# Pooling's running sums on GpSimd, linear attention two quarter blocks later behind its decays, selection spread, gated heads split early

### What does this kernel compute?

```python
def second_block(x, norm_g, w_in, ...):
    h = rmsnorm(x, norm_g[l])
    p = einsum('btd,dc->btc', h, w_in[l])
    gq, gk, gv, gz, ggate, dq, dk, dv, dgate, qi, ki, wi, pu, pgate = split_cols(p)
    glog = log_sigmoid(einsum('btr,rc->btc', gz, gla_gate_w2[l]) + gla_gate_b[l]) / 16
    y_gla = rmsnorm(gla_mixer(gq, gk, gv, glog), gla_norm_g[l]) * silu(ggate)
    y_dsa = dsa_mixer(dq, dk, dv, qi, ki, wi, rel_bias) * silu(dgate)
    y_pool = pool_mixer(pu, pool_w[l], pool_scale[l]) * silu(pgate)
    x = x + einsum('btc,cd->btd', concatenate([y_gla, y_dsa, y_pool]), w_out[l])
    return rmsnorm(x, final_norm_g)

def gla_mixer(q, k, v, glog):            # per head, chunks of 64
    b = cumsum(glog); qe = q * exp(b) * 48 ** -0.5; ke = k * exp(-b); kd = k * exp(b_last - b)
    o = tril(qe @ ke.T) @ v + qe @ S     # S <- exp(b_last) * S + kd.T @ v from chunk to chunk

def dsa_mixer(...):                      # score = sum_h w_h * relu(q_idx_h @ k_idx); 128 best visible keys
    p = softmax(q @ k[idx].T * 64 ** -0.5 + bias); o = p @ v[idx]

def pool_mixer(u, pool_w, pool_scale):   # w in (2, 4, 8, 16), one per group
    pooled = (sum of the last w tokens of u) / min(pos + 1, w) - u
    return (pooled @ pool_w) * pool_scale
```

### Which lines change?

GpSimd computes the pooling differences (`pool_diff`) with the tiles of the indexer's queries and keys as scratch, and VectorE no longer does. The parts of linear attention behind the decayed keys move two quarters later on all engines; the decays and the decayed keys stay. The three `select` calls are put at s = 63, 64 and 66 in place of all at 63. The first four tiles of the output product's right side are split between s = 99 and 106 into tiles of their own, in place of s = 112 and 113, and the final rows get a tile of their own. The mixing product of pooling and its eviction move from 34 and 36 to 40 and 42, and from 75 and 77 to 83 and 85.

```diff
+        yg_hi = sb("yg_hi", [P, GH, T], F32R, ph)
+        yg_lo = sb("yg_lo", [P, GH, T], F32R, ph)
...
         def y_pair(k):
 
+            if k < GH:
+                return yg_hi[:, k, :], yg_lo[:, k, :]
             return (h_hi[:, k, :], h_lo[:, k, :]) if k < KD else (y8_hi[:, :], y8_lo[:, :])
 
         def y_source(m):
@@ -1818,13 +1826,14 @@
         def y_made(eng, m):
 
             if m < GH:
-                eng.wait_ge(gl_O, m + 1)
+                eng.wait_ge(gl_O, GH)
+                eng.wait_ge(pl_d, 2)
             else:
                 eng.wait_ge(y_t, M2 + m - GH + 1)
 
         def y_act(act, line, m):
             y_made(act, m)
-            if m == 0:
+            if m == GH:
                 act.wait_ge(used, FIRST["OUT"])
             r = GV if m < GH else P
...
+        Y_AT = LAST - 13
+
         OUT_AT = {1: (0, (0, 1)), 3: (0, (2, 3)), 5: (1, (0, 1)), 7: (1, (2, 3))}
+
+        def pool_mean(t):
+
+            return work[:, 4, :] if t == 0 else tmp[:, 3, :]
+
+        def pool_diff(pool, line, t):
+            g = nc.gpsimd
+            u, mean = z["pu"][:, t, :], pool_mean(t)
+            pool.wait_ge(epi_free, evicted("pu", t))
+            if t == 0:
+                pool.wait_ge(small_in, 16 * 9)
+            else:
+                pool.wait_ge(gl_e, 2)
+            src, size, sums = u, 1, []
+            for level in range(2 if t == 0 else 4):
+                dst = z["ki" if level % 2 else "qi"][:, :]
+                line.settle()
+                line(g.tensor_copy(dst[:, 0:size], src[:, 0:size]))
+                line(g.tensor_tensor(dst[:, size:T], src[:, size:T], src[:, 0:T - size], ALU.add))
+                src, size = dst, 2 * size
+                sums.append((dst, size))
+            line.settle()
+            for r in range(2):
+                s_w, w = sums[-2 + r]
+                p = slice(64 * r, 64 * r + 64)
+                line(g.tensor_scalar(mean[p, 16:T], s_w[p, 16:T], 1.0 / w, None, ALU.mult))
+                line(g.tensor_tensor(mean[p, 0:16], s_w[p, 0:16], poolc[p, t, :], ALU.mult))
+            line.settle()
+            line(g.tensor_tensor(mean, mean, u, ALU.subtract), pl_d)
...
+            pool_diff(pool, line, 0)
             pool.wait_ge(bias_out2, 16 * DH)
...
                 line(g.memset(am[0:64, :, 64:P], 0.0), gl_m)
+            pool_diff(pool, line, 1)
             for h in range(TOEP, DH):
...
-                if s == 34:
+                if s == 40:
                     pool_mix(0)
-                if s == DSA_AT + 7:
+                if s == DSA_AT + 15:
                     pool_mix(1)
                 for t in range(2):
                     at = s - GLA_AT[t]
-                    if at == 3:
+                    if at == 5:
                         keys_turn(t)
-                    elif at in (4, 7):
-                        gla_scores(2 * t + (at == 7))
-                    elif at == 5:
+                    elif at in (6, 9):
+                        gla_scores(2 * t + (at == 9))
+                    elif at == 7:
                         state_in(t)
-                    elif at in (9, 12):
-                        gla_out(2 * t + (at == 12))
                     elif at in (11, 14):
-                        gla_sum(2 * t + (at == 14))
+                        gla_out(2 * t + (at == 14))
+                    elif at in (13, 16):
+                        gla_sum(2 * t + (at == 16))
...
-                    if kind == "dv":
-                        act.wait_ge(pl_d, 2)
...
-                else:
-                    act.wait_ge(pl_d, 1)
...
-                    elif at == 4:
+                    elif at == 6:
                         keys_out(t)
-                    elif at in (5, 8):
-                        gla_scores(2 * t + (at == 8))
-                    elif at in (10, 13):
-                        gla_out(2 * t + (at == 13))
+                    elif at in (7, 10):
+                        gla_scores(2 * t + (at == 10))
                     elif at in (12, 15):
-                        gla_scale(2 * t + (at == 15))
+                        gla_out(2 * t + (at == 15))
+                    elif at in (14, 17):
+                        gla_scale(2 * t + (at == 17))
                 if s >= DSA_AT and (s - DSA_AT) % 2 == 0:
                     step((s - DSA_AT) // 2)
-                if s == LAST:
-                    for m in range(4):
-                        y_act(act, line, m)
+                if Y_AT <= s < Y_AT + 2 * GH and (s - Y_AT) % 2 == 0:
+                    y_act(act, line, (s - Y_AT) // 2)
...
-            def pool_diff(t):
-                u = z["pu"][:, t, :]
-                dve.wait_ge(epi_free, evicted("pu", t))
-                if t == 0:
-                    dve.wait_ge(small_in, 16 * 9)
-                else:
-                    dve.wait_ge(vt_ps, turned_at(("gv", 2)))
-                    dve.wait_ge(gl_s, 2)
-                at, src, size = 0, u, 1
-                sums = []
-                line.settle()
-                for _ in range(2 if t == 0 else 4):
-                    dst = gE[:, at % 3, :] if at < 3 else tmp[:, 0, :]
-                    line(v_.tensor_copy(dst[:, 0:size], src[:, 0:size]))
-                    line(v_.tensor_tensor(dst[:, size:T], src[:, size:T], src[:, 0:T - size], ALU.add))
-                    line.settle()
-                    src, size, at = dst, 2 * size, at + 1
-                    sums.append((dst, size))
-                for r in range(2):
-                    s_w, w = sums[-2 + r]
-                    p = slice(64 * r, 64 * r + 64)
-                    line(v_.scalar_tensor_tensor(out=work[p, 4 + t, 16:T], in0=s_w[p, 16:T], scalar=1.0 / w,
-                                                 in1=u[p, 16:T], op0=ALU.mult, op1=ALU.subtract))
-                    line(v_.tensor_tensor(work[p, 4 + t, 0:16], s_w[p, 0:16], poolc[p, t, :], ALU.mult))
-                    line.settle()
-                    line(v_.tensor_tensor(work[p, 4 + t, 0:16], work[p, 4 + t, 0:16], u[p, 0:16], ALU.subtract),
-                         pl_d if r else None)
...
-                if s == 29:
-                    pool_diff(0)
-                if s == 36:
+                if s == 42:
                     pool_out(0)
                 for t in range(2):
                     at = s - GLA_AT[t]
                     if at == 2:
                         decayed(t)
-                    elif at == 6:
+                    elif at == 8:
                         states(t)
-                    elif at in (13, 16):
-                        head_gated(2 * t + (at == 16))
+                    elif at in (15, 18):
+                        head_gated(2 * t + (at == 18))
                 r, odd = divmod(s - TOP_AT, 2)
                 if s == TOP_AT + 20:
                     dve.wait_ge(ix_k, line.value(ix_k))
                 if s == TOP_AT + 32:
                     dve.wait_ge(pl_o, 1)
                     line(v_.memset(chosen(0), 0.0))
-                    for i in range(1, TT):
-                        select(i)
+                    select(1)
+                if s == TOP_AT + 33:
+                    select(2)
                 if s == TOP_AT + 35:
-                    pool_diff(1)
+                    select(3)
                 if s >= DSA_AT and (s - DSA_AT) % 2 == 0:
                     step((s - DSA_AT) // 2)
-                if s == DSA_AT + 9:
+                if s == DSA_AT + 17:
                     pool_out(1)
-                if s == LAST + 1:
-                    for m in range(4):
-                        y_dve(dve, line, m)
+                if Y_AT < s <= Y_AT + 2 * GH and (s - Y_AT) % 2 == 1:
+                    y_dve(dve, line, (s - Y_AT) // 2)
```

More of the change, by code:

```diff
@@ L182, in program @@
         x_rows = sb("x_rows", [P, TT, D], F32, ph)
+        ph.close()
+        ph = ExitStack()
+        yg_hi = sb("yg_hi", [P, GH, T], F32R, ph)
+        yg_lo = sb("yg_lo", [P, GH, T], F32R, ph)
+        sb("z_gv_end", [P, T], F32, ph)
+        out_rows = sb("out_rows", [P, TT, D], F32, ph)
         ph.close()
@@ L440, in final_copy_act @@
             act.wait_ge(fin_ps, j + 1)
-            line(nc.scalar.activation(x_rows[:, :, j * P:(j + 1) * P],
+            line(nc.scalar.activation(out_rows[:, :, j * P:(j + 1) * P],
                                       B[2 + j % 2][:, :].rearrange("p (t n) -> p t n", n=P), ACT.Copy), fin_cp)
@@ L462, in final_source @@
                 return B[3 + t % 2][:, t * P:(t + 1) * P]
-            return x_rows[:, t, a * P:b * P]
+            return out_rows[:, t, a * P:b * P]
         def final_act(act, line):
@@ L474, in final_act @@
                 for a, b in FIN:
-                    line(nc.scalar.activation(x_rows[:, t, a * P:b * P], final_source(t, a, b), ACT.Copy,
+                    line(nc.scalar.activation(out_rows[:, t, a * P:b * P], final_source(t, a, b), ACT.Copy,
                                               scale=token_rstd(t)), fin_even)
@@ L489, in final_dve @@
```

(6 more changed lines are left out.)

### What does the profiler show before the change?

How to read it: one execution, slowest core, us unless ns; L and a number is a source line. 1 busy time by engine, 2 the same in 40 slices (tenths; PEclk the granted TensorE clock), 3 DMA queues, 4 the chain that set the end, 5 groups by cost and what they waited for, 6 DMA issues and landing times.

```text
span 2447.9 us, 30379 instructions
## 1 busy us (share of the span) xinstructions
PE 2390.8 (98%) x11030; PEld 1912.9 (78%) x11030; DVE 1279.0 (52%) x1975; ACT 861.7 (35%) x1320; POOL 183.1 (7%) x315
## 2 busy tenths in 40 slices
PE   7999999999899999999999999999999999999998
PEld 4888888677588888888888878888888888866766
DVE  5886334455568883343333355555533333478554
ACT  3222223566542322232322243343432222343443
POOL 1212000000001110000000013331000000100000
PEclk9999999999999999999999999999999999999899
DMA  7899332322149973323333321222333333331211
GB/s 266 269 287 290 115 94 74 93 61 58 46 141 288 287 248 106 88 78 102 94 98 107 89 76 53 60 60 76 89 94 94 101 110 98 68 84 44 69 52 52
DMA packets 420385, 285.27 MB, mean 117 GB/s; under 512 B 22690, under 2 KB 397788, under 8 KB 420304
## 3 DMA queue, kind: packets, MB, share of 16 engines
q1 hardware_dynamic: 397888, 207.64, 29.2%
q0 software_dynamic: 20896, 73.80, 9.1%
q10 hardware_dynamic: 1520, 2.77, 0.4%
HBM read 281.85 MB, written 6.72 MB: 118 GB/s over the span
## 4 chain that ended last, share of the span: by engine, by line
PE 91%; DVE 4%; DMA 1%; ACT 1%; SPq 1%; issue 1%; POOL 0%; ACTq 0%; DVEq 0%; POOLq 0%
PE bank L660 13%; PE bank L661 13%; PE bank L662 13%; PE bank L828 7%; PE bank L830 7%; PE bank L829 6%; PE bank L1436 4%; PE bank L1438 4%; PE bank L1437 4%; PE bank L1463 2%; PE bank L695 2%; PE bank L697 2%; PE bank L696 1%; PE bank L1081 1%; PE bank L1108 1%; PE bank L675 1%
## 5 line engine op out<-in xcount | busy, mean ns | idle before, releaser
L618 DVE TENSOR_TENSOR w_lo<-raw,w_hi 128x1024 fp32r<-128x1024 f32 (+1 forms) x333 | 435.9, 1309 | 428.9 <-ACT w_hi L600 424.3
L600 ACT ACTIVATE w_hi<-raw 128x1024 fp32r<-128x1024 f32 (+1 forms) x333 | 371.9, 1117 | 488.3 <-PE bank L662 242.4
L660 PE MATMUL bank<-h_hi,w_hi 128*128 128x512 f32 x1344 | 523.1, 389 | 2.3 <-DVE w_lo L618 2.3
L662 PE MATMUL bank<-h_hi,w_lo 128*128 128x512 f32 x1344 | 522.9, 389 | 0.0
L661 PE MATMUL bank<-h_lo,w_hi 128*128 128x512 f32 x1344 | 522.8, 389 | 0.0
L660 PEld LDWEIGHTS bank<-h_hi,w_hi 128*128 128x128 f32 x1344 | 252.3, 188 | 55.6 <-DVE w_lo L618 3.1
L661 PEld LDWEIGHTS bank<-h_lo,w_hi 128*128 128x128 f32 x1344 | 252.3, 188 | 52.4
L662 PEld LDWEIGHTS bank<-h_hi,w_lo 128*128 128x128 f32 x1344 | 252.3, 188 | 52.1
L828 PE MATMUL bank<-g_hi,w_hi 128*128 128x512 f32 x704 | 277.8, 395 | 0.0
L830 PE MATMUL bank<-g_hi,w_lo 128*128 128x512 f32 x704 | 276.0, 392 | 0.0
L829 PE MATMUL bank<-g_lo,w_hi 128*128 128x512 f32 x704 | 273.2, 388 | 0.0
(11 more groups left out here) (394 smaller groups left out, 3054.1 us busy)
## 6 DMA issues: line engine op xcount, KB each, us to landing
raw<-in_ffn_w_in SPq DMA_DIRECT2D x176, 512.0 KB, 3.8
ada<-in_ada_w POOLq DMA_DIRECT2D x128, 512.0 KB, 5.0
raw<-in_ffn_w_down SPq DMA_DIRECT2D x64, 704.0 KB, 4.6
raw<-in_hgrn_w_in SPq DMA_DIRECT2D x32, 512.0 KB, 4.1
raw<-in_attn_w_qkv SPq DMA_DIRECT2D x24, 512.0 KB, 3.8
raw<-in_w_in SPq DMA_DIRECT2D x22, 512.0 KB, 3.8
ada_first<-in_ada_w SPq DMA_DIRECT2D x16, 512.0 KB, 10.8
bias_scratch<-bias_lines POOLq DMA_DIRECT2D x14, 320.0 KB, 8.6
```

The source lines that it names most:

```text
L600: line(nc.scalar.activation(w_hi[:, n % 2, 0:k * P], raw[:, n % 4, 0:k * P], ACT.Copy), hi_ready)
L618: line(nc.vector.tensor_tensor(w_lo[:, n % 2, 0:k * P], raw[:, n % 4, 0:k * P], w_hi[:, n % 2, 0:k * P].bitcast(F32), ALU.subtract), lo_ready)
L660: nc.tensor.matmul(out_ap, wh, xh, start=(k == 0), stop=False)
L662: last = nc.tensor.matmul(out_ap, wl, xh, start=False, stop=end)
```

### What were the times without the change?

| | |
|---|---|
| median of three runs | 2441.7 us (2441.41 to 2447.54) |
| the profiled execution, its time | 2449.56 us |
| its span in the trace | 2447.9 us |
| busy: TensorE, VectorE, ScalarE, GpSimd | 98%, 52%, 35%, 7% |
| chain of work that ended last | TensorE 91%, VectorE 4%, the rest 1% or less each |
| mean granted clock of TensorE over the span | 0.989 |

### What happened to the run time?

New time over old: 0.9953, so close to no change.

The changed kernel takes 2435.4 us (median of 12 runs, 2430.0 to 2438.2); the kernel before, run beside it, 2447.3 us (12 runs, 2441.4 to 2450.7; the three runs known ahead gave 2441.7). The ratio is 0.9953, with a 95% interval of 0.9944 to 0.9962: 11.5 us faster, 9 to 14 us. The forecast was 19 us less, 2423 us, counted from the 2441.7 us.

A forecast was written before the change was run, and what follows sets the result against it. TensorE was taken to bound the end, waiting for VectorE where the change acts. 11 of 14 us of waits and 8 of 12 us of slow clock come back: 2441.7 - 19 = 2423 us, range 2413 to 2436 us.

The forecast's parts named there:

- the term for waits: From 1980 us on TensorE waits 14.0 us for VectorE; 11 of the 14 us were to come back.
- a milder form: GpSimd slowing VectorE while both run, which would eat some microseconds only.
- the term for the clock: Slow clock behind TensorE's longest waits, about 12 us; 8 of the 12 us were to come back.
- The way to the other side: At the first mixing product: if GpSimd's sums took 35 us, TensorE would stand some 18 us; time about 2450 us.

### Why was the prediction wrong in size?

The direction was right, and so was the ground of it: TensorE sets the end, it waited for VectorE, and taking work from VectorE's list ahead of the waits brought time back. The size was not. The kernel became 11.5 us faster (ratio 0.9953, 0.9944 to 0.9962) where 19 us were forecast: of the two terms of the sum, waits and clock, the one for waits was nearly twice too large.

Not all of the distance between the forecast 2423 us and the measured 2435.4 us is the change's. The kernel before was put at 2441.7 us, the median of three runs; over twelve runs beside the changed kernel it was 2447.3 us. These 5.6 us are in the starting point, and the other 7 us are the smaller gain. That the 2435.4 us still lie inside the range, 2413 to 2436 us, is by its very edge.

**The main cause of the gain.** In the projection of the second block VectorE works through one list in order, and the low weights that TensorE needs for its next block stand in that list behind whatever was put ahead of them. TensorE went on past the selections 94.3 us after its last indexer product before the change and 84.2 us after it in the changed kernel: 10.1 of the 12.7 us by which the profiled span fell. The rows of TensorE (start, length, what it did), first before the change and then behind it:

```profile
2170.77 1.12 PE L1944 MATMUL bank<-z_ggate,z_qi 32*128 32x512 f32 x2
2265.04 0.77 PE L1436 MATMUL bank<-h_hi,w_hi 128*128 128x512 f32 x1 [3.41 <-DVE w_lo L618]
```

```profile
2171.65 1.12 PE L1986 MATMUL bank<-z_ggate,z_qi 32*128 32x512 f32 x2
2255.80 0.76 PE L1442 MATMUL bank<-h_hi,w_hi 128*128 128x512 f32 x1 [4.07 <-DVE w_lo L624]
```

VectorE's list explains them: the first pooling sums (3.5 us) left it, the last selection (4.8 us) went behind the split of the low weights, and VectorE's idle time between these points fell by 4.0 us (9.0 to 5.0 us), less 2.0 us by which a selection became slower. That makes 10.3 us. The experiments agree on the two large parts, the shift of linear attention by two quarters and the spread of the three selections. With linear attention at its old place 3.9 us were lost, most of the waits only changing place. With the three selections together again all 12 us were lost, since the shift had put the states of linear attention at the same quarter as the selections, and there TensorE stood 12.8 us for them. So shift and spread belong together. With the first sums back on VectorE TensorE passed the selections 2.0 us later. The second set of sums, which left VectorE's list just behind the split, was not tried alone.

**The step that failed** is the term for waits: "I leave about 2 us of wait ahead of the selected attention and 1 us at the output product: 11 of the 14 us come back". TensorE's waits at these places fell from 14.0 to 8.0 us, so 6.0 us came back. Of the 5 us that did not:

- 2.0 us are GpSimd slowing VectorE. The second set of sums ran beside the selection over 384 keys, which took 6.1 us in place of 4.1, and the wait behind it was 4.1 us. With the sums held back until the selections were done, the selection took 4.1 us, the wait 1.9 us, and the kernel some 2.4 us less, with overlapping intervals. The prediction named this ("a milder form, GpSimd slowing VectorE") and did not put it in the sum.
- 1.7 us, the rest of the 5.7 us of wait that were left ahead of the selected attention over the 2 us assumed, are VectorE's own list. With the second selection behind the split as well, the longest wait of 4.1 us, GpSimd's part of it included, fell to 0.6 us and the kernel took some 3.4 us less, with intervals that overlap a little.
- 1.3 us stand at the end: taking away the wait of 3.2 us for the heads' low parts uncovered another, since TensorE then waited 2.3 us for ScalarE to copy turned probabilities. With the heads split late again the kernel took the same time as the changed one (0.9952 against 0.9953), so this part of the change, put at 2.2 us of waits and up to 3 us of clock, gave nothing that can be told from noise, which is about 4 us either way here.

Summing the waits as if each stood for itself was the fault behind it. Where one engine's list sets the pace, a wait taken away at one place turns up at the next, as the run with linear attention at its old place showed: 4.6 us more at the keys, 2.8 us less at the low weights.

**The clock.** Eight of the 12 us of slow clock were to come back, and in the profiled pair that was about right: from the last indexer product to the last scores of the selected attention the kernel took 10.5 us less, of which waits give 5.1 us, and from there to the end 3.1 us less, of which waits give 0.9; the other 7.6 us go with the clock. (Together 13.6 us; 0.9 us of it went ahead of the indexer, where the changed kernel was that much later.) But the reason given, that the clock falls behind the longest waits, is only half of it. With the second selection behind the split and the longest wait down to 0.6 us, the granted clock still fell to half, at a point where TensorE had been busy for 10 us, ending in the small output products of linear attention. The changed kernel shows the same a second time: TensorE was busy throughout from 2262 to 2268 us at full clock (1.00), ending in the same products, and the clock then stood at 0.56 and 0.50 until 2271 us. That cost was not to be had by removing waits; it is a part of why removing the 4.1 us wait gave 3.4 us and not the 7 us expected. It does not come each time: with the heads split late, where the order of work up to there is the same, TensorE did the same products at the same distance and the clock stayed full from 2262 to 2280 us, and earlier output products passed at full clock too (1.00 from 2210 to 2232 us in the changed kernel). What exactly makes it fall there is open, and that the term for the clock came out near its size is partly luck. The clock near the end differs between executions as well: 1.00 from 2380 to 2390 us in the changed kernel, 0.84 with the second selection behind the split. So how much of the 3.1 us that the profiled pair shows there stands in the medians is not shown.

**The way to the other side**, GpSimd being so slow with the sums that TensorE stands at pooling's first mixing product, did not happen: the first set took 8.3 us there (2175.1 to 2183.5 us) against VectorE's 3.5, and TensorE took it up at 2191.0 us, 7.5 us later. What moving the first set alone is worth stays open: with it back on VectorE the ratio was 0.9965 (0.9953 to 0.9978), 2.9 us more with an interval that overlaps the changed kernel's, while TensorE's waits in that trace grew by 1.1 us only.

### What carries over to other kernels?

Where an engine in order feeds the critical one, add up its list up to each point of release, in place of the waits, and ask which items can stand behind the release: moving one more selection across it went with 3.4 us here, and taking the first sums to another engine with 2.9 us, which the runs cannot tell from nothing. Before moving work to GpSimd, look at what VectorE does beside it, and start it where VectorE has slack. And moves that hang on the same order of work are judged together: the shift without the spread lost everything.

### What did the runs show of the hardware?

VectorE and GpSimd slow each other, and not evenly. Beside GpSimd's sums VectorE's two-tensor addition took 1.64 in place of 0.56 us and its scan 1.20 in place of 0.95 us; the reduction stayed at 0.55 us and the MAX8 of the first stretch at 1.47 us for three. GpSimd pays too: the same copy of 128x4 took 0.73 us beside the scan and 0.19 us in the run where the sums came later. The Trainium skill has the rule on its page "SBUF — State Buffer", section "Who interferes with whom": a VectorE instruction with two SBUF inputs contends with a GpSimd instruction that reads SBUF, and one with at most one input does not, outside its two-port performance modes. By that rule, the trace agrees for the addition, the scan and the reduction. Instructions with one tensor as input were slowed too, beside GpSimd's multiplication by a constant (0.64 in place of 0.36 us at 2253.89 us, 0.82 in place of 0.48 us at 2256.10 us); which mode they ran in no run here shows. The trace does not agree in two places: the subtraction that makes the low weights, two SBUF inputs, took its usual 1.23 us at 2180.76 us, although the record of a GpSimd multiplication ran from 2180.15 to 2181.60 us, and 1.21 us at 2254.45 us beside another that ran to 2255.17 us. Beside an addition on GpSimd, in the run with the second sums later, the same subtraction took 1.87 us.

On GpSimd the additions over 128 partitions and 504 to 511 columns took 1.03 to 1.24 us and a multiplication by a constant over 64x496 1.45 to 1.67 us in the changed kernel, against 0.67 to 0.68 us for either on VectorE before, where the second includes the subtraction.
